# Reordering small work at the starts of three stages of an encoder kernel, and one subtraction moved from VectorE to GpSimd

## The edit

There are five edits. (1) In natten the subtraction for V's low part of head 0 goes from DVE, step 2, to the head of POOL's list, ahead of `table(1)`; POOL there waits for `v0_hi`. (2) In out_proj POOL splits one quarter after mix 4, one after mix 5 and two after mix 7. (3) On PE in out_proj side tiles 0 and 1 are both turned first; the side half of tile 0 is multiplied pair by pair (`first_side`: four hi x hi, four hi x lo, then four lo x hi, with the wait for the low part ahead of the last four); the side half of tile 3 comes ahead of the main loop, with the turn of main tile 0 in its middle. `g.attn_normed` is a semaphore of natten for it to wait on. (4) In the gate ACT does tanh(8) ahead of square(7), and in later steps the high part of h, the latents and tanh come ahead of the cast of a kvup quarter. (5) In the odd layer POOL waits for the last row of h before its first split.

```diff
--- before.py
+++ after.py
@@ -915,6 +915,7 @@
         rows_of = lambda ap: ap.rearrange("p (w b) d -> p w b d", w=4)
         weighted = lambda u, a, part: ps_pv[:, u % 2, a * P + part * DH:a * P + (part + 1) * DH]
         NTILES, NPAIRS = HEADS * NA_T, HEADS * NA_U
+        g.attn_normed = (normed, NPAIRS - 1)
 
         @g.block("natten").sync
         def _(sp):
@@ -992,7 +993,9 @@
                                    ALU.subtract).then_inc(vsplit, 1)
 
 
-            pool.wait_ge(*projected)
+            pool.wait_ge(v0_hi, 1)
+            pool.tensor_tensor(rows_of(V[:, 0])[:, :, :, DH:P], rows_of(even.v_raw), rows_of(V[:, 0])[:, :, :, 0:DH].bitcast(F32),
+                               ALU.subtract).then_inc(v0_lo, 1)
             for h in range(1, HEADS):
                 table(h)
                 split_v(h)
@@ -1143,11 +1146,7 @@
                         minimum(2 * u + a)
                 if 0 <= u - 2 < NPAIRS:
                     low(u - 2)
-                if u == 2:
-
-                    dve.wait_ge(v0_hi, 1)
-                    dve.tensor_tensor(rows_of(V[:, 0])[:, :, :, DH:P], rows_of(even.v_raw), rows_of(V[:, 0])[:, :, :, 0:DH].bitcast(F32),
-                                      ALU.subtract).then_inc(v0_lo, 1)
+
                 if u >= 4:
                     norm(u - 4)
                 if 0 <= u - 2 < NPAIRS:
@@ -1376,7 +1375,7 @@
             second = list(quarters(f"out{l}_b"))
             for t in range(NT):
                 mix_a(t)
-                if t in (4, 5, 6, 7):
+                for _ in range({4: 1, 5: 1, 7: 2}.get(t, 0)):
                     split_quarter(g, pool, second.pop(0))
             ple.split_weights(pool, 0)
             ple.split_rows(pool, 0)
@@ -1487,9 +1486,20 @@
                 if t >= 4:
                     pe.wait_ge(squared, t - 3)
                 products(0, t, range(2), False)
-                if t == LEAD - 1:
+                if t == LEAD:
                     turn_main(0)
                 products(0, t, range(2, 4), False)
+
+            def first_side():
+                pe.wait_ge(*g.attn_normed)
+                pe.wait_ge(hi, split("side", 0))
+                for a, m in THREE:
+                    if a:
+                        pe.wait_ge(lo, split("side", 0))
+                    for k in range(4):
+                        if m == a and k % 2 == 0:
+                            pe.wait_ge(g.w_ready, QBASE[PIDX[f"out{l}_a"]] + k // 2 + 1)
+                        pe.matmul(product_at(0), g.XT[a][:, k, 0:P], w_at(g, f"out{l}_a", m, k * HALF, HALF), start=k + a + m == 0, stop=False)
 
             def turn_main(t):
                 pe.wait_ge(mixed, t + 1)
@@ -1498,8 +1508,11 @@
                 rows_turned(pe, mix[:, t % 2], half_at("main", t), g.ident[:], 4).then_inc(turned, 1)
 
             turn_side(0)
-            for t in range(LEAD):
-                turn_side(t + 1)
+            turn_side(1)
+            first_side()
+            for t in range(1, LEAD + 1):
+                if t < LEAD:
+                    turn_side(t + 1)
                 side_half(t)
             for t in range(NT):
                 if t + 1 < NT:
@@ -1508,7 +1521,7 @@
                 products(0, t, range(4, KC), True)
                 if t + LEAD + 1 < NT:
                     turn_side(t + LEAD + 1)
-                if t + LEAD < NT:
+                if t and t + LEAD < NT:
                     side_half(t + LEAD)
             for step in range(NT):
                 if step < 4:
@@ -1656,22 +1669,22 @@
             for u in range(U + 3):
                 if u == 1:
                     g.split_x1(act, NT - 1)
-                if u < NT:
+                if u <= NT:
                     tanh(u)
                 if 1 <= u <= U:
                     square(u - 1)
                 if u in (1, 2):
                     high_quarter(g, act, second.pop(0))
+                if 0 <= u - NT - 2 < NT:
+                    high_h(u - NT - 2)
+                if 0 <= u - NT - 3 < NT:
+                    latents(u - NT - 3)
+                if NT < u < U:
+                    tanh(u)
                 if NT <= u < NT + 4:
                     if u == NT:
                         act.wait_ge(mm_done, NT)
                     high_quarter(g, act, after.pop(0))
-                if 0 <= u - NT - 2 < NT:
-                    high_h(u - NT - 2)
-                if 0 <= u - NT - 3 < NT:
-                    latents(u - NT - 3)
-                if NT <= u < U:
-                    tanh(u)
 
         @g.cur.vector
         def _(dve):
@@ -1966,6 +1979,7 @@
             qs = list(quarters("qlat"))
 
             pool.wait_ge(*g.gate_mm)
+            pool.wait_ge(g.h_rows, 2 * NT)
             split_quarter(g, pool, qs[0])
             pool.wait_ge(g.kv_sq, NT)
             rms_scale(pool, g, g.ss_kv[:], 1, kv_pool, 0)
```

## What the kernel has to compute

```python
h = rmsnorm(x)
q, k, v, g_a, u_a, u_b, g_b = split(h @ w_in)
a = softmax(q k^T * scale + bias) v            # 8 heads, an 8 x 16 window
u = silu(layernorm(conv(u_a * sigmoid(u_b)))) * silu(g_b)
x = x + rmsnorm(concat(a * silu(g_a), u) @ w_out)
x = x + sigmoid(x @ w_g) * (p @ w_e)           # the token gate
h = rmsnorm(x)                                 # and on into the odd layer
```

## The kernel as it stood

| what | us |
|---|---|
| median of 3 runs | 893.97 |
| lowest and highest | 892.34, 895.62 |
| the profiled execution | 892.83 |
| its longest core span (core 3) | 891.0 |
| spans of the 8 cores | 875.8, 882.1, 886.8, 891.0, 874.6, 887.4, 877.1, 886.8 |
| PE busy on core 3 | 849.7 (95%) |
| DVE, ACT, POOL busy on core 3 | 569.4, 342.9, 401.4 |

### Its profile

How to read it: one execution, slowest core, us unless ns; L and a number is a source line. 1 busy time by engine, 2 the same in 40 slices (tenths; PEclk the granted TensorE clock), 3 DMA queues, 4 the chain that set the end, 5 groups by cost and what they waited for, 6 DMA issues and landing times.

```text
span 891.0 us, 12096 instructions; the slowest of 8 cores (874.6 to 891.0 us)
## 1 busy us (share of the span) xinstructions
PE 849.7 (95%) x4572; PEld 720.9 (81%) x4572; DVE 569.4 (64%) x951; ACT 342.9 (38%) x671; POOL 401.4 (45%) x277
## 2 busy tenths in 40 slices
PE   6999999999999989999998999998999979999897
PEld 5778888888888879999787888877889967788675
DVE  4579999999997867868220783334547555743432
ACT  4732023303243357877232222223333444634241
POOL 0003021403044368696657772712215765495871
PEclk9999999999999998989899999998999989999999
DMA  8831132633453536886684784545413631135341
GB/s 258 267 96 48 47 107 106 178 82 126 142 161 110 189 116 227 240 237 167 202 239 131 256 280 154 183 125 171 148 71 123 172 103 62 50 116 167 106 147 46
DMA packets 63187, 132.66 MB, mean 149 GB/s; under 512 B 10713, under 2 KB 23641, under 8 KB 63001
## 3 DMA queue, kind: packets, MB, share of 16 engines
q1 hardware_dynamic: 62553, 130.18, 47.5%
q0 software_dynamic: 576, 1.70, 0.7%
HBM read 97.98 MB, written 32.31 MB: 146 GB/s over the span
## 4 chain that ended last, share of the span: by engine, by line
PE 78%; DMA 5%; ACT 5%; DVE 4%; POOL 3%; issue 3%; SPq 2%; ACTq 0%; DVEq 0%; POOLq 0%
PE ie_ps L240 15%; PE ie_ps L243 15%; PE od_ps L2334 9%; PE gt_ps L1736 9%; PE op_ps L1474 8%; PE na_ps_pv L1047 5%; PE na_ps_t L1029 2%; DMA w_raw<-wall 2%; PE gt_ps_kv L1772 2%; PE gt_ps_p L1752 2%; DMA ie_x<-x 1%; PE op_ps L1161 1%; PE od_ps L2344 1%; PE na_ps_s L1015 1%; POOL w_lo_part L173 1%
## 5 line engine op out<-in xcount | busy, mean ns | idle before, releaser
L187 POOL TENSOR_TENSOR w_lo_part<-w_raw,w_hi_part 128x1024 fp32r<-128x1024 f32 x32 | 76.8, 2406 | 180.5 <-ACT w_hi_part L180 180.4
L640 DVE SCALAR_TENSOR_TENSOR ie_ps<-ie_u,ie_wconv,ie_ps 128x1024 f32<-128x1024 f32 x120 | 154.5, 1287 | 2.7
L171 POOL TENSOR_TENSOR w_hi_part<-w_raw,zero 128x1024 fp32r<-128x1024 f32 x36 | 70.2, 1951 | 67.5 <-PE od_ps L2334 39.3
L173 POOL TENSOR_TENSOR w_lo_part<-w_raw,w_hi_part 128x1024 fp32r<-128x1024 f32 x36 | 89.3, 2481 | 2.8
L240 PE MATMUL ie_ps<-rows_hi,w_hi_part 128*128 128x512 f32 x224 | 87.4, 390 | 0.2 <-ACT ie_tanh L542 0.2
L240 PE MATMUL ie_ps<-rows_lo,w_hi_part 128*128 128x512 f32 x224 | 87.2, 389 | 0.0
L240 PE MATMUL ie_ps<-rows_hi,w_lo_part 128*128 128x512 f32 x224 | 87.2, 389 | 0.0
L243 PE MATMUL ie_ps<-w_hi_part,rows_hi 128*128 128x512 f32 x192 | 75.5, 393 | 0.0
L243 PE MATMUL ie_ps<-w_hi_part,rows_lo 128*128 128x512 f32 x192 | 74.8, 389 | 0.0
L243 PE MATMUL ie_ps<-w_lo_part,rows_hi 128*128 128x512 f32 x192 | 74.7, 389 | 0.0
L180 ACT CAST w_hi_part<-w_raw 128x1024 fp32r<-128x1024 f32 x40 | 41.7, 1051 | 66.1 <-DMA w_raw<-wall 52.6
(11 more groups left out here) (322 smaller groups left out, 2243.4 us busy)
## 6 DMA issues: line engine op xcount, KB each, us to landing
w_raw<-wall SPq DMA_DIRECT2D x72, 512.0 KB, 4.1
w_flat<-x_fm SPq DMA_DIRECT2D x16, 256.0 KB, 11.0
ie_x<-x SPq DMA_DIRECT2D x8, 512.0 KB, 12.3
w_hi_part<-k_parts SPq DMA_DIRECT2D x8, 512.0 KB, 6.0
w_hi_part<-q_parts SPq DMA_DIRECT2D x8, 512.0 KB, 6.2
op_in<-x SPq DMA_DIRECT2D x8, 512.0 KB, 6.1
x<-op_in SPq DMA_DIRECT2D x8, 512.0 KB, 3.7
gt_x<-x SPq DMA_DIRECT2D x16, 256.0 KB, 4.8
```

The costliest lines, as they stand in the source:

```text
L171: pool.tensor_tensor(hi, raw, g.zero[:, 0:1].broadcast_to([P, QCOLS]), ALU.add).then_inc(g.w_hi, 1)
L173: pool.tensor_tensor(lo, raw, hi.bitcast(F32), ALU.subtract).then_inc(g.w_ready, 1)
L187: pool.tensor_tensor(g.W[1][:, slot, off:off + QCOLS], g.raw[:, n % 2, :], g.W[0][:, slot, off:off + QCOLS].bitcast(F32), ALU.subtract).th ...
L640: dve.scalar_tensor_tensor(ps_c, ubuf[:, cc, s:TOK + s], wconv[:, cc, s:s + 1], ps_c, ALU.mult, ALU.add).then_inc(taps, 1)
```

## A guess before measuring

PE, 78% of the chain, was taken as the bound, through standing and low clock. Core 3's terms gave -12.9 us (878.1); core 5, at 881.3, plus 1.8 and 1.1 set 884.2 us; own range 882 to 887, wider 878.5 to 890.5.

## On the chip

Change in run time: -1.0%.

The changed kernel took 885.18 us (median of 5 runs; 893.97 before, also 5). The ratio is 0.990, 95% interval 0.985 to 0.995. In some executions a pair of cores, or a whole die, had a lower granted clock (0.81 in the profiles) for a long stretch; the ratios leave these executions out, and where too few others are left no interval is given. The profiled execution took 883.12 us; its page and its list of cores answer to the earlier trace rows.

A forecast was written before the change was run, and what follows sets the result against it.

The forecast's parts named there:

- rival 5: More than forecast: low clock at natten's start vanishes too, core 7 wins clock in the gate; 880 to 882 us; chance 0.12.
- A: Start of natten, V's low part moved to POOL: -1.1 us on cores 3 and 5, +1.4 on 0 and 7.
- Rival 2: Natten: GpSimd becomes the bound and the clock follows once, 5.2 us on core 7; time 891.3; chance 0.12.
- Rival 3: Natten heads 1, 3, 5, 7: GpSimd bound and low clock each time, 5.2 us each; time 906.9; chance 0.04.
- Rival 6: Start of natten: DVE's work slows POOL's subtraction from 2.37 to 4.4 us; time 888.2; chance 0.05.
- the rule of one port: Natten: POOL shares SBUF ports with DVE, turning the 1.1 us gain into about 1.0 loss; weighed, not adopted.
- C: Output projection on PE: side half of tile 0 by terms, -0.55 us; side half 3 moved ahead, -0.67.
- B: Output projection, POOL's quarter splits reordered so mix 7 comes earlier: -1.8 us on core 3, -0.7 on core 5.
- rival 4: Output projection gives its gains back at the fourth quarter or x1's rows; 885.4 us, with core 7 887; chance 0.12.
- D: Gate, ScalarE's order: two stops gone, -4.25 us, and half clock after them, -3.4; -7.65 on core 3.
- E: Last h row: POOL holds the first qlat split back, so PE's wait of 1.15 us goes.
- Rival 1: The gate gains nothing: another wait replaces the two stops and the clock falls as before; 888.6 us; chance 0.12.

The follow-up runs named there:

- d_only: The kernel before with only the gate's new order on ScalarE; ratio to the kernel before 0.992 (0.988 to 0.996).
- b_e: The kernel before with only the new quarter-split order on POOL and the wait ahead of the first qlat split; output projection 103.7 us, no ratio given.
- quarters: The changed kernel with V's low part of head 0 on DVE in four quarters, one ahead of each weigh; natten 93.2 us, no ratio given.

## Looking back

### Why the prediction was right, and where a step of it failed

I forecast 884.2 us (878.5 to 890.5) and faster; it was 885.18. The slowest core did change and the time did fall by less than core 3's own gain. But the sum came close with one wrong step in it, and with half clock in two stages left out (rival 5 had it for natten, at 0.12).

*A failed.* I took -1.1 on cores 3 and 5 because core 3 ran at the low clock there, "and its PE arrives later than the table: free". I had read a consequence as a condition: that half clock came after the 1.14 us stop, and the change removed the stop. At 2.4 GHz PE is there before the table on every core, as on core 0 in the earlier trace rows. The stop of 1.14 went and one of 1.53 came, on all eight cores: 0.4 lost, where I had 1.1 gained on two of the three cores that I summed. The size of the push was right: table(1) took 5.23 without DVE's subtraction, so 1.4 of the 2.37 was left. For the cores at full clock I had written 1.4 lost; the net of the two stops is 0.4, since what the weigh gains is spent in the second stop. Rival 2's place was right, and its half clock came on four cores, each time within 2 us of the end of the stop: on 3 and 4 (means of 0.89 over 326 to 342) and, where natten began later, on 5 and 7. Core 7, for which I had priced it at 5.2, over 8 us from there (columns as in the windows above):

```profile
341.00:349.00 8.00, 7.66 (x39) 7.57 (x39) 5.42 (x24) 5.07 (x16) 7.68 (x4) 0.57 0.85 255
```

That is worth 8 us x 0.43 = 3.4. Rival 3's place, the later odd heads, shows too: PE stands 0.5 to 1.2 us at heads 3, 5 and 7 on three, four and four cores. But the kernel before has such stops on four cores (up to 1.54), and d_only, which also lacks A, has one of 1.53: they are not shown to be A's.

*Rival 6 and the rule of one port.* POOL's subtraction ran 2.37 us on core 3 with DVE's PSUM-fed work beside it, so that work did not slow it, as the 953 ns of the earlier trace rows said; that rival falls.

*C and B* held on core 3: its three waits are gone, but for a new 0.29 on `attn_normed`, which I had not counted. Of these the 0.67 for the gate load is not shown to be C's gain: in the kernel before only core 3 had that wait, and six of the 64 cores in profiles with C have it (0.4 to 1.2). I took 0.5 back for the fourth quarter; core 3 gave back nothing, and the profiles with B show 0.3 to 1.8 on single cores, inside the ends of 0 and 2.26 that I kept. With the waits for x1's rows (2.57 on core 1 of the changed kernel) rival 4 came true on single cores, not on those that I summed. Core 3's stage fell by 6.2 us (106.7 to 100.4) where I had 3.0: the term that I missed is the half clock there, 6 us at 0.50 before (423 to 429), 1.00 now, worth 3.0. Whether the edits ended it stays open: it had set in before the 0.55 stop, and three of the eight cores of the changed kernel still have less than 1.00 between 408 and 432, where six had before.

*D and E* held in each part. On core 3 first turn to last fell from 75.9 to 68.1, 7.8 us, where the sum has 2.85 + 3.4 + 1.15 = 7.4; up to the first turn it fell by 1.4, as forecast. On the mean of the cores that part fell by 0.7 only: cores 0 and 1 stood 1.21 and 0.95 us at a gate product that waited for a tanh (b_e, without D, has the same wait with 1.36), and cores 4 to 7 had a clock of 0.81 for 6 to 8 us of it. Rival 1 falls.

*The cores.* Core 3 came to 869.0, not 878.1. The 9 us between are the half clock of the output projection (3.0), natten's (96.95 to 92.37, 4.6 where I had 1.1, with 0.84 instead of 0.53 over 330 to 341) and 2.7 behind the last turn of h, which I had not summed. Core 5 came to 877.5 (881.3 forecast), core 7 to 881.3 (883.2 at most). Core 5's output projection fell by 7.7 us, where I had 1.25: besides half clock there (0.53 over 423 to 430), its waits in the kernel before held this row, which I left out of the sum and which is gone on that core:

```profile
PE op_ps L1161 <- DVE rows_lo L1443: 2.6, 1, 2.6
```

Core 7 began natten 2.9 us later than before, at a granted clock of 0.95 in the first 100 us, which no step of mine holds. I had taken the time from core 5's 881.3, although my own sum had core 7 later; core 5 came out 3.8 lower, and core 7 by chance at that same 881.3. That the time came out within 1 us of the forecast is in part this luck.

### What to carry to other kernels

Before an operation is moved to an idle engine, ask who waits for the next thing on that engine's list, at full clock and on the fastest core: the first wait that goes away only uncovers the next one, here 1.1 us won and 1.5 lost. A slow clock seen beside a stall may be its consequence; slack that rests on it goes with the stall. In an in-order queue, work that nobody needs for one more step (a weight cast, a quarter split) belongs behind the link of the chain that feeds the bounding engine, and more so when it waits for a load.

### What the runs showed of the hardware

DVE instructions with two inputs in SBUF and POOL instructions hold each other up as whole instructions: in `quarters` a 128 x 256 subtraction on DVE took 0.41 us on core 6 (the third quarter) and 2.89 on core 4 (the fourth), where it began 0.04 us after a POOL table half of 2.6 us and ended 0.3 after it. The Trainium skill, SBUF — State Buffer, section "SBUF: two separate sides", says that whichever of two such instructions starts first, if the POOL instruction reads SBUF, holds the shared ports for its whole length; the 2.89 agrees.

Half clock does not follow every stop. After the 1.14 us stop of the kernel before, four of eight cores ran below 1.00 from 326 to 342 us (0.68 to 0.89 in the mean); after the stop of 1.52 to 1.55 us of the changed kernel again four did (0.89 over 326 to 342 on cores 3 and 4, 0.57 over 341 to 349 on 5 and 7), and core 0, with a stop of 1.55, stayed at 1.00. A third level, 0.81, stands in ten of the fourteen profiles, each time on two neighbouring cores together (0 and 1, 2 and 3, 4 and 5, 6 and 7) and for the same length; the profile of the kernel before has none of it, that of the changed kernel 15 us on core 0 and 67 on core 7. Here cores 3 and 2 of the second run of the changed kernel, then core 0 of the same die, over the same 80 us:

```profile
20.00:100.00 80.00, 78.75 (x300) 65.02 (x299) 61.13 (x80) 28.75 (x43) 12.74 (x9) 0.81 0.46 144
...
20.00:100.00 80.00, 80.00 (x307) 66.62 (x306) 63.27 (x82) 28.25 (x43) 12.72 (x9) 0.81 0.42 136
...
20.00:100.00 80.00, 77.12 (x336) 62.43 (x336) 62.85 (x81) 28.86 (x44) 12.80 (x9) 1.00 0.46 141
```
